# GLA's gate scans spread over the four slots of a block, and S5's core with its parts overlapped and two of its copies on ScalarE

**Trace summary.** One profiled execution on the slowest core, in us unless ns is written; L12 is line 12 of the kernel. 1 busy time (PEld: TensorE's weight loads), 2 busy tenths in 40 slices (PEclk: granted clock), 3 DMA queues, 4 the chain that ended last, 5 costly groups with the idle time before them and its releaser, 6 DMA issues.

```text
span 2016.3 us, 28565 instructions; the slowest of 8 cores (2002.2 to 2016.3 us)
## 1 busy us (share of the span) xinstructions
PE 1661.9 (82%) x9344; PEld 826.5 (41%) x9344; DVE 870.0 (43%) x1182; ACT 777.9 (39%) x1531; POOL 747.0 (37%) x689
## 2 busy tenths in 40 slices
PE   1679797982579989999982857778999999999997
PEld 1334343441335434444441433334444444455443
DVE  2455545442410667553451544454553044332235
ACT  1353545442455313443541522222435622333353
POOL 1155545652328777666431011224553000000034
PEclk9799898986689999999995975657999999999998
DMA  9543222336443342333456563334362222222145
GB/s 189 105 120 125 85 96 84 116 105 162 130 85 55 72 85 68 78 76 68 129 180 142 189 109 102 95 88 88 130 161 94 42 42 31 33 42 42 22 147 167
DMA packets 102828, 200.68 MB, mean 100 GB/s; under 512 B 9936, under 2 KB 54112, under 8 KB 102688
## 3 DMA queue, kind: packets, MB, share of 16 engines
q1 hardware_dynamic: 67744, 146.25, 23.0%
q0 software_dynamic: 33712, 48.29, 16.3%
q10 hardware_dynamic: 1232, 4.33, 0.6%
HBM read 189.58 MB, written 57.54 MB: 123 GB/s over the span
## 4 chain that ended last, share of the span: by engine, by line
PE 69%; DVE 10%; DMA 6%; ACT 6%; issue 5%; POOL 1%; SPq 1%; POOLq 0%; ACTq 0%; DVEq 0%
PE psd_m L1455 23%; PE psu_m L1435 20%; PE ring_g L447 6%; PE ring_g L436 3%; PE big_s L1937 3%; PE ring_g L513 3%; PE big_s L1819 2%; DMA win_s<-s_w_in 1%; DMA m_g<-m01p 1%; DMA xt_m<-xa_p 1%; PE big_s L1887 1%; PE big_s L1889 1%; DVE hn_m L2189 1%; DMA tab_dr<-qar_m 1%; DMA D_s<-kp_dr 1%
## 5 line engine op out<-in xcount | busy, mean ns | idle before, releaser
L1455 PE MATMUL psd_m<-wd_m,aT_m 128*128 128x512 bf16 (+1 forms) x2176 | 477.8, 381 | 13.2 <-DVE facc_m L1557 9.1
L1435 PE MATMUL psu_m<-hT_m,wu_m 128*128 128x424 bf16 (+4 forms) x2560 | 475.8, 348 | 15.1 <-ACT ar_m L1493 14.9
L1557 DVE TENSOR_TENSOR facc_m<-psd_m,facc_m 128x1024 f32<-128x1024 f32 (+1 forms) x204 | 249.4, 1224 | 502.0 <-PE psd_m L1455 502.0
L1493 ACT ACTIVATE ar_m<-psu_m 128x424 bf16<-128x424 f32 (+4 forms) x320 | 166.1, 521 | 485.0 <-PE psu_m L1435 482.1
L1435 PEld LDWEIGHTS psu_m<-hT_m,wu_m 128*128 128x128 bf16 x2560 | 251.6, 100 | 236.6 <-issue 36.2
L1455 PEld LDWEIGHTS psd_m<-wd_m,aT_m 128*128 128x128 bf16 (+1 forms) x2176 | 212.0, 99 | 274.2 <-issue 55.4
L1484 ACT ACTIVATE aT_m<-ar_m 128x424 bf16<-128x424 bf16 (+4 forms) x320 | 168.1, 546 | 1.5 <-ACT qar_m L1256 1.5
L1601 POOL TENSOR_TENSOR facc_m<-facc_m,xt_m 128x1024 f32<-128x1024 f32 (+1 forms) x34 | 79.9, 2351 | 148.3 <-DVE facc_m L1547 148.3
L447 PE MATMUL ring_g<-win_g,hT_g 128*128 128x512 bf16 x512 | 123.0, 396 | 9.3 <-DVE ntmp_g L799 9.2
L1567 POOL DMA_DIRECT2D wu_m<-w_up x32 | 24.8, 777 | 228.6 <-PE psu_m L1435 186.5
L1570 POOL DMA_DIRECT2D wd_m<-w_down x16 | 12.3, 769 | 231.4 <-PE psd_m L1455 198.3
(11 more groups left out here) (327 smaller groups left out, 2369.2 us busy)
## 6 DMA issues: line engine op xcount, KB each, us to landing
wu_m<-w_up POOLq DMA_DIRECT2D x32, 512.0 KB, 9.5
xt_m<-xa_p SPq DMA_DIRECT2D x32, 512.0 KB, 6.2
wd_m<-w_down POOLq DMA_DIRECT2D x16, 1024.0 KB, 10.9
xr_g<-xp SPq DMA_DIRECT2D x18, 512.0 KB, 3.7
S_g<-sg SPq DMA_DIRECT2D x16, 512.0 KB, 4.0
glas<-S_g SPq DMA_DIRECT2D x16, 512.0 KB, 3.0
xa_p<-xr_g SPq DMA_DIRECT2D x16, 512.0 KB, 2.6
xb_p<-facc_m SPq DMA_DIRECT2D x16, 512.0 KB, 4.2
```

The lines of the kernel that those rows point to most:

```text
L1435: ins = pe.matmul(m.psu[k % 2][:, 0:n], lhsT=m.wu[w % 2][:, kc, f % 4 * 128:(f % 4 + 1) * 128], rhs=m.hT[:, kc, t0:t0 + n], start=(kc == 0 ...
L1455: ins = pe.matmul(m.psd[kd % 2][0:n, half * 512:(half + 1) * 512], lhsT=a_rows(m, b, bi, f, i), rhs=m.wd[(b + f // 4) % 2][:, f % 4, half ...
L1493: act.activation(out=m.ar[k % 2][:, 0:n], in_=m.psu[k % 2][:, 0:n], func=AF.Relu).then_inc(s.relu, 1)
L1557: dve.tensor_tensor(out=m.facc[0:n, i, :], in0=m.psd[kd % 2][0:n, :], in1=m.facc[0:n, i, :], op=ALU.add).then_inc(s.f, 1)
```

**Timings so far.**

| | us |
|---|---|
| median of the runs | 2018.52 |
| lowest of the runs | 2016.27 |
| the profiled execution | 2017.8 |
| its span, slowest core | 2016.3 |
| all eight cores | 2002.2 to 2016.3 |
| TensorE busy | 1661.9 (82%) |
| VectorE busy | 870.0 (43%) |
| ScalarE busy | 777.9 (39%) |
| GpSimd busy | 747.0 (37%) |

**Task.**

```python
D_MODEL, BATCH, SEQ, DEC_BATCH, DEC_SEQ = 1024, 8, 2048, 128, 4
# layer 0: GLA mixer, then MLP; layer 1: S5 mixer, then MLP; each with x = x + post_norm(sub(pre_norm(x)))

def gla_mixer(xn, h0, ...):                     # 4 heads, dk 128, dv 256, chunks of 64
    q, k, v, r, gl = split(xn @ w_in)
    g = log_sigmoid(gl @ w_gate_up + b_gate) / 16
    bcum = cumsum(g within a chunk of 64)       # the scans
    q_in, k_in = q * exp(bcum - b_ref), k * exp(b_ref - bcum)   # b_ref: bcum at the chunk's middle
    o = masked(q_in k_in^T) v + (q * exp(bcum)) @ state before the chunk
    return (rmsnorm(o) * silu(r)) @ w_out, last state

def s5_mixer(xn, h0_re, h0_im, ...):            # 64 groups of 16 channels, 64 complex states each
    u = xn @ w_in
    h_t = lam * h_(t-1) + B u_t                 # complex, diagonal lam
    y = Re(C h) + d_skip * u
    z = gelu(y)
    return (z @ w_glu_a) * sigmoid(z @ w_glu_b), last h
```

**Change tried.** GLA: the eight q and k projections of the next block are spread two to a slot, where slots had 0, 3, 3 and 2. The gates of block b + 2 move from the fourth slot of block b to the third, the scans from the first slot of a block to the fourth slot of the one before (for block 1 ahead of the loop), and ScalarE's exponentials ahead of the silu. At the start only `ident` and `gpre` are waited for before the first norm; the gate's bias and the masks `m01` and `m01s` have a semaphore of their own, for which VectorE waits after three norms and two copies.

S5: the sample columns leave `U` and get a tile `Uall`, made once. The transposes for part j + 2 are done ahead of `outputs(j)`, and VectorE's copy of `U` moves to ScalarE, between the gelus of part j; `states(j, 0)` and `states(j, 1)` have a PSUM bank each and run back to back. `kernel_K(0)` and its way through DRAM move into the phase of the input projection, and `SyncE` loads the tables and X ahead of K's turn. Both halves of `back(j + 1)` are done in VectorE's own round of that part.

```diff
...
     if b < 3:
-        out += gla_qk(b + 1)[{0: slice(0, 0), 1: slice(0, 3), 2: slice(3, 6), 3: slice(6, 8)}[i]]
-    if i == 3 and b < 2:
+        out += gla_qk(b + 1)[2 * i:2 * i + 2]
+    if i == 2 and b < 2:
         gl, *gates = gla_front(b + 2)
...
     load_x(0)
-    load_x(1)
     sp.dma_start(out=m.ident[:], in_=T["ident_bf"]).then_inc(s.const_in, 16)
     sp.dma_start(out=m.gpre[:], in_=bc_rows(T["g_pre_mix"][0:1, :])).then_inc(s.const_in, 16)
-    sp.dma_start(out=m.nbg[:, :], in_=T["gla_b_gate"].rearrange("o (h p) -> p (o h)", p=128), allow_slow_non_contiguous=True).then_inc(s.const_in, 16)
+    load_x(1)
+    sp.dma_start(out=m.nbg[:, :], in_=T["gla_b_gate"].rearrange("o (h p) -> p (o h)", p=128), allow_slow_non_contiguous=True).then_inc(s.gate_in, 16)
     load_x(2)
     load_x(3)
-    sp.dma_start(out=m.m01s, in_=T["m01s"]).then_inc(s.const_in, 16)
-    sp.dma_start(out=m.m01[:, :], in_=T["m01p"][:, 0:512]).then_inc(s.const_in, 16)
+    sp.dma_start(out=m.m01s, in_=T["m01s"]).then_inc(s.gate_in, 16)
+    sp.dma_start(out=m.m01[:, :], in_=T["m01p"][:, 0:512]).then_inc(s.gate_in, 16)
     load_x(4)
...
-    pe.wait_ge(s.const_in, 16 * 5)
+    pe.wait_ge(s.const_in, 16 * 2)
     for p in range(5):
...
         act.copy(out=m.kinT[t % 2][:, :, :], in_=m.tb[:, 0:H, :]).then_inc(s.kinT, 1)
+        if t % 4 == 0 and t // 4 < 3:
+            decays(t // 4 + 1)
         if t + 1 < TILES:
             o_copy(t - 1)
-        if t % 4 == 3 and t // 4 < 2:
+        if t % 4 == 2 and t // 4 < 2:
             gl_copy(t // 4 + 2)
             prenorm(t + 11)
-        if t % 4 == 0 and t // 4 < 3:
-            decays(t // 4 + 1)
-        if t % 4 == 3 and t // 4 < 2:
+        if t % 4 == 2 and t // 4 < 2:
             front(t // 4 + 2)
...
     dve.memset(m.lc[:, :, 0:1], 0.0).then_inc(s.setup, 1)
-    dve.wait_ge(s.const_in, 16 * 5)
-    dve.tensor_scalar(out=m.nbg[:, :], in0=m.nbg[:, :], scalar1=-1.0, scalar2=None, op0=ALU.mult).then_inc(s.setup, 1)
+    dve.wait_ge(s.const_in, 16 * 2)
     prenorm(0)
         hT_copy(p - 1)
+        if p == 2:
+            dve.wait_ge(s.gate_in, 16 * 3)
+            dve.tensor_scalar(out=m.nbg[:, :], in0=m.nbg[:, :], scalar1=-1.0, scalar2=None, op0=ALU.mult).then_inc(s.setup, 1)
...
     v_copy(0)
+    for h in range(H):
+        scan(1, h)
     prenorm(10)
             postnorm(t - 2)
+        if t % 4 == 0 and t // 4 < 3:
+            chunk_refs(t // 4 + 1)
+            for p in range(2):
+                d_ref(t // 4 + 1, p)
         if t + 1 < TILES:
         dve.tensor_tensor(out=m.att[t % 2], in0=m.pa[:, :, :], in1=m.maskT[:, :].rearrange("p (o t) -> p o t", o=1).broadcast_to([128, H, 128]), op=ALU.mult).then_inc(s.att, 1)
-        if t % 4 == 0 and t // 4 < 3:
-            nb = t // 4 + 1
-            for h in range(H):
-                scan(nb, h)
+        scans = t % 4 == 3 and t // 4 < 2
+        if scans:
+            for h in range(2):
+                scan(t // 4 + 2, h)
         state(t)
         gate_out(t)
-        if t % 4 == 0 and t // 4 < 3:
-            chunk_refs(nb)
-            for p in range(2):
-                d_ref(nb, p)
+        if scans:
+            for h in range(2, H):
+                scan(t // 4 + 2, h)
+        if t + 10 <= TILES and t % 4 == 2:
+            hT_copy(t + 10)
         for use in gla_slot_front(t):
                 qk(use)
-        if t + 10 <= TILES:
+        if t + 10 <= TILES and t % 4 != 2:
             hT_copy(t + 10)
...
 def s5_trans():
-    order = [("x", p) for p in range(17)] + [("XT", 0, 0), ("XT", 0, 1)]
+    order = [("x", p) for p in range(17)] + [("US",)]
     for j in range(PARTS):
-        order += [("UT", j, 0), ("UT", j, 1), ("US", j)]
-        order += [("XT", j + 1, 0), ("XT", j + 1, 1)] if j + 1 < PARTS else []
+        order += [("XT", j, 0), ("XT", j, 1), ("UT", j, 0), ("UT", j, 1)]
     order += [("Z", 0), ("Z", 1)]
...
         m.us, m.Us = sb("us", [64, D], BF16), sb("Us", [48, 4 * D], BF16)
+        m.Uall = sb("Uall", [128, NG, 16], BF16, AT["us"])
         m.Us0 = m.z[0:16, 0:4, :]
...
         m.Kp = [sb(f"Kp{i}", [128, 2, 368], BF16) for i in range(2)]
-        m.U = [sb(f"U{i}", [128, 8, 272], BF16) for i in range(2)]
+        m.U = [sb(f"U{i}", [128, 8, 256], BF16) for i in range(2)]
         m.ra, m.rb, m.vp = [sb(n, [128, 2, 2, 128], F32) for n in ("ra", "rb", "vp")]
...
             sp.dma_start(out=m.dI[:, :, :], in_=T["s5dI"]).then_inc(s.par_in, 16)
-        if p == 6:
+        if p == 4:
             load_W2(0)
...
             load_W2(2)
+        if p == 14:
+            turn_K(0)
     sp.wait_ge(s.hn, 17)
     sp.dma_start(out=m.gain[:], in_=bc_rows(T["g_post_mix"][1:2, :])).then_inc(s.gpost_in, 16)
-    turn_K(0)
     for j in range(-1, PARTS - 1):
-        if j + 2 < PARTS:
-            turn_K(j + 2)
+        if j >= 0 and j + 2 < PARTS:
+            sp.wait_ge(s.g, 4 * (j + 1))
+            load_tab(j + 2)
         if 2 <= j + 3 < PARTS:
             load_X(j + 3)
+        if 1 <= j + 1:
+            turn_K(j + 1)
         if 0 <= j and j + 3 < PARTS:
             load_W2(j + 3)
-        if j >= 0 and j + 2 < PARTS:
-            sp.wait_ge(s.g, 4 * (j + 1))
-            load_tab(j + 2)
+
 def s5_sp_glu(sp, T, m, s, src, dst, mm, ms):
     def load_xr(i):
...
             ins.then_inc(s.psT, 1)
-        if j == 0:
-            pe.wait_ge(s.Us, 1)
-        b = take(("US", j))
-        for g in range(8):
-            ins = pe.transpose(out=b[0:64, g, 0:16], in_=m.Ug[:, 8 * j + g, :, :].rearrange("p r c -> p (r c)"), identity=m.ident[0:16, 0:16])
+
+    def us_trans():
+        pe.wait_ge(s.Us, 3)
+        b = take(("US",))
+        for g in range(NG):
+            ins = pe.transpose(out=b[0:64, g // 8, g % 8 * 16:g % 8 * 16 + 16], in_=m.Ug[:, g, :, :].rearrange("p r c -> p (r c)"), identity=m.ident[0:16, 0:16])
         ins.then_inc(s.psT, 1)
     def states(j, h):
         k = 2 * j + h
-        pe.wait_ge(s.U, 3 * j + 3)
-        pe.wait_ge(s.W3, 2 * j + 2)
-        if k >= 1:
-            pe.wait_ge(s.rot, 4 * (k - 1) + 2)
-            pe.wait_ge(s.Vs, k)
-        else:
-            pe.wait_ge(s.zero, 6)
+        pe.wait_ge(s.U, 4 * j + 2 * h + 2)
+        pe.wait_ge(s.W3, 2 * j + h + 1)
+        if j >= 1:
+            pe.wait_ge(s.rot, 4 * (k - 2) + 2)
         for b in range(2):
             for g2 in range(2):
-                o = slice(g2 * 64, g2 * 64 + 64)
+                o, g = slice(g2 * 64, g2 * 64 + 64), 2 * pr + g2
                 for ri in range(2):
-                    pe.matmul(m.big[o, b, 144 * ri:144 * ri + 144], lhsT=m.W3[j % 2][:, pr, 0, ri, o], rhs=m.U[j % 2][:, 2 * pr + g2, 128:272], start=True, stop=False)
-                    ins = pe.matmul(m.big[o, b, 144 * ri + 16:144 * ri + 144], lhsT=m.W3[j % 2][:, pr, 1, ri, o], rhs=m.U[j % 2][:, 2 * pr + g2, 0:128], start=False, stop=True)
+                    c0 = 256 * b + 128 * ri
+                    pe.matmul(m.big[o, h, c0:c0 + 128], lhsT=m.W3[j % 2][:, pr, 0, ri, o], rhs=m.U[j % 2][:, g, 128:256], start=True, stop=False)
+                    ins = pe.matmul(m.big[o, h, c0:c0 + 128], lhsT=m.W3[j % 2][:, pr, 1, ri, o], rhs=m.U[j % 2][:, g, 0:128], start=False, stop=True)
+        ins.then_inc(s.V, 1)
+
+    def sample_states(j):
+        if j >= 1:
+            pe.wait_ge(s.Vs, j)
+        else:
+            pe.wait_ge(s.Uall, 1)
+            pe.wait_ge(s.zero, 5)
+        if j >= 2:
+            pe.wait_ge(s.zs, 2 * (j - 1))
+        for g in range(8):
+            o, pr = slice(g % 2 * 64, g % 2 * 64 + 64), g // 2
+            for ri in range(2):
+                c0 = 256 + 32 * pr + 16 * ri
+                ins = pe.matmul(m.big[o, 5, c0:c0 + 16], lhsT=m.W3[j % 2][:, pr, 0, ri, o], rhs=m.Uall[:, 8 * j + g, :], start=True, stop=True)
         ins.then_inc(s.V, 1)
     def outputs(j):
...
                 pe.matmul(m.big[:, bank, r0:r0 + 256], lhsT=U[:, g, 0:128], rhs=D_[:, g, :], start=True, stop=False)
-                pe.matmul(m.big[:, bank, r0 + 128:r0 + 256], lhsT=U[:, g, 144:272], rhs=D_[:, g, 0:128], start=False, stop=False)
+                pe.matmul(m.big[:, bank, r0 + 128:r0 + 256], lhsT=U[:, g, 128:256], rhs=D_[:, g, 0:128], start=False, stop=False)
                 pe.matmul(m.big[:, bank, r0:r0 + 256], lhsT=Hin[rows, pr, 0, :], rhs=W2[rows, 0, pr, :], start=False, stop=False)
             pe.wait_ge(s.zs, 2 * j)
+        pe.wait_ge(s.Vs, min(j + 2, PARTS))
         for g in range(8):
             rows, out = slice(64 * g2, 64 * g2 + 64), m.big[32 + 32 * g2:48 + 32 * g2, 5, r0:r0 + 64]
-            pe.matmul(out, lhsT=U[:, g, 128:144], rhs=D_[:, g, 64:128], start=True, stop=False)
+            pe.matmul(out, lhsT=m.Uall[:, 8 * j + g, :], rhs=D_[:, g, 64:128], start=True, stop=False)
             pe.matmul(out, lhsT=m.h0b[rows, 4 * j + pr, 0, :], rhs=W2[rows, 0, pr, 0:64], start=False, stop=False)
...
         in_proj(p)
+        if p == 9:
+            kernel_K(0)
+    us_trans()
     w3_trans(0)
```

(99 more changed lines are left out.)

**Outcome.** Faster: a run takes 3.7% less time than it did.

The changed kernel took 1947.16 us in the median (1940.68 at the lowest) beside 2026.32 us for the kernel before. Some runs of both were disturbed by the chip and count in these medians, not in the ratio. The ratio is 0.9628, with a 95% interval of 0.9581 to 0.9675: on 2018.5 us that is 75 us less, 66 to 85 us. The profiled execution took 1940.88 us, its slowest core (core 1) has a span of 1939.3 us, and all eight spans lie between 1924.3 and 1939.3 us.

The account below looks back on a forecast made before the run. The prediction took TensorE's 17 us as the bound of each S5 part at the clock of its rows; 44 us there, 15 us ahead of first outputs and 19 us in GLA sum to 78 us: 2018.5 to 1940 us, range 1908 to 1974.

Parts of the forecast that it names:

- The sum: Whole kernel: 44 us from S5's periods, 15 us ahead of its first outputs, 19 us from GLA; 78 us less.
- the period of 17 us: S5's core: a part costs its busiest engine, TensorE's 17 us; seven periods fall from 163.5 to 119 us, 44 us back.
- a rise of the clock: S5's core: with a denser TensorE the clock may rise; VectorE, with 11 us and a GpSimd wait, then sets the pace.
- The head of the core: S5 before first outputs: K's way through DRAM lies under the projections; an estimated 15 us of 34 remain, 15 us gained.
- late x tiles: S5's input projections: SyncE, held up by K's turn, brings the last two x tiles some 4 us late.
- The start of GLA: GLA's start: three norms go ahead of the wait for m01, which lasted until 32.75 us; some 5 us gained.
- 7 us back in each of two blocks: GLA: stretches with scans and exponentials lose about 9 us of TensorE in two blocks; 7 us each expected back.
- the late gl projection: GLA's third slots: a late gl projection, together with S5 parts of 27 us, would bring the whole to 2045 us.
- way to the other side: S5: D's arrival, outputs and ScalarE's copies close a one-period cycle; parts of 27 us, 20 us lost; slower given 0.02.

**Why the prediction came out right in its sum and wrong in two of its terms.**

**The sum.** 78 us less was forecast, 75 us (66 to 85) were measured. That is two misses that cancel, and so the closeness is luck: S5's core gave 76 us where 59 were forecast, and GLA gave 1 us where 19 were forecast.

**Main cause.** The core of S5 went from 207.4 to 131.3 us because the rotation, scans and GpSimd work of one part now run under TensorE's outputs of the part before it. Before, a part was a ring of 24.2 us: outputs, transposes, K, the second half's states, VectorE, and only then states and outputs again. With the second half's states alone put behind the outputs again, all else changed, the core took 156.9 us and the period was 15.1 to 18.4 us. With the transposes alone put back behind the outputs it took 139.0 us, with K of part 0 alone put back behind the projections 139.6 us, with the copies of u alone back on VectorE 133.0 us. These four differences come to 25.6 + 7.7 + 8.3 + 1.7 = 43 of 76 us. The remaining 33 us belong to what they do together and to parts that were not undone singly (both halves' states with a bank each, both back-multiplications in one round, the sample columns in one tile); how they divide was not tried, and no run undid the whole of the S5 change.

**The step that failed in S5: the period of 17 us.** The prediction took TensorE's 17.05 us of busy time in a part, at a granted clock of 0.60, as the length of a part, and named a rise of the clock as possible only. The clock rose: in a full part of the changed kernel it is 0.87, TensorE is busy for 12.13 us and the period is 13.3 us. In the part of the same trace that ran at 0.60 the period is 16.9 us, the forecast figure; on other cores a part took 12.0 us at 1.00 and 14.3 us at 0.71. So the overlap removed the waits (24.2 to 17 us), and the rise of the clock took the rest (17 to 13.3 us). Before, the outputs, 11 us of each cycle, had run at 0.50, after a stretch with TensorE busy for 5.16 of 12.50 us. With the second half's states alone put back behind the outputs a part took 18.3 us at 0.63, and another 17.8 us at 0.87 with 5.5 us of waiting: one step of the order costs both. That the clock rose because TensorE's waits shrank is read from these rows; no run changed the clock alone. The Trainium skill, "TensorE: Matmul & The Clock Gate", "What's actually happening", says that "the default state is throttled, and activity releases the throttle"; these rows agree.

Between the first outputs and the transposes of z the time went from 173.4 to 110.9 us, 62.5 us less where 44 were forecast, though on the slowest core the waits for `D` ahead of parts 1 and 7 took 5.8 and 6.3 us of it.

**The head of the core.** Forecast was 15 us from K of part 0 leaving the path: of 34 us ahead of the first outputs some 15 us would remain, and 4 us would go to late x tiles. The time from the last input projection to the first outputs went from 34.1 to 20.4 us, 13.7 us. Both terms were off and nearly cancel: the steps that remain take 20.4 us, and the late x tiles cost nothing (ScalarE waited 0.3 us for one, and the input projections took 75.6 us where they had taken 78.5). But the head was not all a gain: part 1 then waits for its own `D`. With K of part 0 put back the first outputs came 17.6 us later and the core was only 8.3 us longer.

**The start of GLA.** Forecast were 5 us, from three norms going ahead of the wait for the mask `m01`. Three norms do go ahead of it (core 1), and in the median of the cores TensorE's first projection of gl comes 6.0 us earlier, at 38.5 us; `m01` itself landed only 1.2 us earlier in the median (31.2 to 30.0 us). At the first output projection it is 9.9 us (155.6 to 145.7 us). With the order of the slots alone put back it is 7.4 us, so 2.5 us of it came from the slots and the scans ahead of the loop.

**The step that failed in GLA: 7 us back in each of two blocks.** The prediction took the 9 us by which TensorE is less busy in a stretch with the scans as mostly recoverable. The four slots from the third of one block to the second of the next became longer instead, from 94.8 and 92.0 us to 99.7 and 97.2 us. With only the order of the slots put back they took 94.9 and 92.1 us. Two things are in the trace.

First, the third slots. The gl projection needs the copy of hT made in the same slot, and VectorE does that copy behind the state, the sample state and the gating. VectorE and then TensorE of the changed kernel, core 1:

```profile
159.57 1.65 DVE L808 SCALAR_TENSOR_TENSOR S_g<-S_g,decS_g,ring_g 128x256 f32<-128x256 f32 x4
161.32 1.66 DVE L792 SCALAR_TENSOR_TENSOR og_g<-po_g,ro_g,sr_g 128x256 bf16<-128x256 f32 x4
162.90 0.68 DVE L730 COPY hT_g<-tb_g 128x1024 bf16<-128x1024 bf16 x1
163.73 8.14 PE L436 MATMUL ring_g<-hT_g,win_g 128*16 128x512 bf16 x24 [2.73 <-DVE hT_g L730]
...
175.11 1.31 PE L513 MATMUL ring_g<-wout_g,oT_g 128*128 128x512 bf16 x5 [1.74 <-ACT G_g L597]
```

The 24 matmuls at the same place in the kernel before, core 6:

```profile
173.89 5.34 PE L436 MATMUL ring_g<-hT_g,win_g 128*128 128x512 bf16 x24
```

TensorE waits 2.73 us, and 24 matmuls of 512 columns, 5.34 us at full clock in the kernel before, then take 8.14 us; the slot's mean clock is 0.88, before it was 1.00. With the gates' matmuls behind them and ScalarE's exponentials of the gates holding up the output projection (1.74 us) the slot has 29.6 us instead of 20.5 us. The slot behind it, rid of the gates, gives back 1.8 us (24.1 to 22.3 us). The prediction named the late gl projection only as part of its way to the other side and gave it no price of its own.

Second, the gain of the spread scans is small. The next block's first two slots together go from 50.2 to 47.8 us. The scans have left the first of them, but the references of the chunks now stand at its head, ahead of the copy of the attention, and meet GpSimd there. VectorE:

```profile
203.48 1.28 DVE L799 SCALAR_TENSOR_TENSOR ntmp_g<-ring_g,rs_g,gpost_g 128x1024 f32<-128x1024 f32 x1 [1.08 <-POOL rs_g L939]
204.68 0.18 DVE L743 COPY cr_g<-G_g 128x32 f32<-128x32 f32 x1
204.97 2.33 DVE L745 TENSOR_TENSOR lc_g<-G_g,cr_g 128x32 f32<-128x32 f32 x1
207.41 0.90 DVE L747 TENSOR_TENSOR ga_g<-lc_g,cr_g 128x32 f32<-128x32 f32 x1
208.41 0.88 DVE L750 TENSOR_TENSOR ga_g<-ga_g 128x16 f32<-128x16 f32 x1
...
212.16 0.68 DVE L876 TENSOR_TENSOR qkS_g<-pa_g,maskT_g 128x512 bf16<-128x512 f32 x1
```

GpSimd in the same stretch:

```profile
204.91 2.35 POOL L945 TENSOR_TENSOR xr_g<-ntmp_g,xr_g 128x1024 f32<-128x1024 f32 x1 [1.61 <-DVE ntmp_g L799]
207.21 1.05 POOL L962 TENSOR_TENSOR Gs_g<-kin_g,fk_g 128x512 bf16<-128x512 bf16 x1
208.22 1.05 POOL L962 TENSOR_TENSOR Es_g<-qin_g,fq_g 128x512 bf16<-128x512 bf16 x1
```

The masked attention, for which TensorE's next matmuls wait, starts 8.7 us after the post-norm of that slot (203.48 to 212.16 us); in the kernel before it started 1.8 us after it (210.54 to 212.34 us). That this and not the order of ScalarE's exponentials makes that slot as long as it is was read from the trace and not tried apart.

**The way to the other side**, as the prediction named it, was that the arrival of `D`, the outputs and ScalarE's copies close a cycle of one period, with parts of 27 us. It did not come: on the slowest core `D` ended a wait of TensorE only ahead of part 1 and of part 7, 5.8 and 6.3 us. Ahead of part 7 the step from part to part is short, 9.6 us, and `D` lands 10.6 us after VectorE's last piece of K (1283.67 to 1294.32 us).

**What to carry to other kernels.**

Where a stage waits in a ring and its clock is low, forecast the overlapped stage at both clocks: here a part cost 16.9 us at 0.60, 13.3 us at 0.87 and 12.0 us at 1.00, and the higher clock came with the overlap. Read all cores before a number is put down to an edit: the mask landed at 25.8 us on one core and at 30.0 us in the median of the same kernel. Look for the cycle in the chain, not in the table of waits: 29.7 us of waiting for tables went away with a reordered load and the time stayed (ratio 0.9991). When work moves one slot earlier, ask in each in-order stream what now stands ahead of its input; in GLA a copy of 0.68 us behind 3.3 us of other work was the first step of a slot that became 9 us longer.

**What the runs showed of the hardware.**

Small VectorE instructions lasted as long as a GpSimd instruction beside them. The three tensor_tensor of 128x32 and 128x16 above took 2.33, 0.90 and 0.88 us, and ended at 207.30, 208.31 and 209.29 us, next to GpSimd's ends at 207.26, 208.26 and 209.27 us; at the start of GLA in the kernel before, with only 128x1 instructions on GpSimd, the same three took 0.20, 0.19 and 0.17 us. The scans show it too: four of them took 8.34 us beside GpSimd's multiplications in the kernel before, and 4.57 us for the first block, where GpSimd had only 128x1 instructions. The Trainium skill, "SBUF — State Buffer", "Who interferes with whom", says that a VectorE instruction with two SBUF inputs contends with a GpSimd instruction that reads SBUF; these times agree.

A small transfer's time depends on what else is being moved. K leaves in four pieces of 23 KB. They landed 8.53 us after the last issue while a weight of 2048 KB was on its way and two loads of 512 KB stood ahead of them in SyncE's stream; in the kernel before they landed after 7.40 us for part 0, while two weights of 2048 KB were on their way and no such load stood ahead; and after 1.61 us when none of these was.
